# Adaptive modulation ahead of a float32 projection: scale before shift, weights stationary, ten tiles normalised early

**Profiler page.** The page is one execution under the profiler, slowest core; times in us unless marked ns, Lnnn a source line. Parts: engine busy times, 40 slices in busy tenths (PEclk is TensorE's granted clock), DMA queues, the critical chain, the costliest instruction groups (busy, mean ns, idle before and its releaser), DMA issues. The chain is left out here.

```text
span 2281.2 us, 33235 instructions
## 1 busy us (share of the span) xinstructions
PE 2183.4 (96%) x13671; PEld 2096.2 (92%) x13671; DVE 1143.3 (50%) x1646; ACT 785.9 (34%) x1357; POOL 88.6 (4%) x42
## 2 busy tenths in 40 slices
PE   7999999979998999999999999999999999989995
PEld 3999877979998999999999999988999999979995
DVE  4778464662127444544411222237888888873222
ACT  4511133141114111211222243346666666662110
POOL 0000000000000112112100000000000000000000
PEclk9999999989998999999999999999999999999997
DMA  8355343582215544665622644342444443215224
GB/s 325 134 171 181 126 156 115 212 337 87 84 52 194 144 140 120 198 152 138 164 88 78 238 160 153 135 185 107 158 157 158 157 157 149 98 63 188 87 70 187
DMA packets 104018, 342.20 MB, mean 150 GB/s; under 512 B 12512, under 2 KB 39264, under 8 KB 93664
## 3 DMA queue, kind: packets, MB, share of 16 engines
q1 hardware_dynamic: 103904, 340.60, 43.4%
HBM read 225.70 MB, written 114.82 MB: 149 GB/s over the span
## 5 line engine op out<-in xcount | busy, mean ns | idle before, releaser
L819 PE MATMUL p_ps<-p_h_hi,p_w_hi 128*128 128x384 f32 x1152 | 268.5, 336 | 9.3 <-DVE p_h_lo L997 4.7
L819 PE MATMUL p_ps<-p_h_hi,p_w_lo 128*128 128x384 f32 x1152 | 268.0, 335 | 0.0
L819 PE MATMUL p_ps<-p_h_lo,p_w_hi 128*128 128x384 f32 x1152 | 268.0, 335 | 0.0
L819 PEld LDWEIGHTS p_ps<-p_h_hi,p_w_hi 128*128 128x128 f32 x1152 | 207.0, 189 | 10.0 <-issue 9.9
L819 PEld LDWEIGHTS p_ps<-p_h_lo,p_w_hi 128*128 128x128 f32 x1152 | 207.0, 189 | 0.0
L819 PEld LDWEIGHTS p_ps<-p_h_hi,p_w_lo 128*128 128x128 f32 x1152 | 206.8, 189 | 0.0
L1702 PE MATMUL o_ps<-o_y_hi,o_w_hi 128*128 128x384 f32 x768 | 176.9, 338 | 19.6 <-DVE o_w_lo L1750 16.8
L1998 PE MATMUL a_ps<-a_v_hi,a_at_hi 128*128 128x256 f32 x576 | 174.2, 302 | 4.1 <-DVE a_g L2155 4.1
L2041 ACT ACTIVATE a_e<-a_ps,a_nmax 128x1152 f32<-128x1152 f32 x127 | 155.3, 1223 | 62.2 <-DVE a_nmax L2102 62.2
L1702 PE MATMUL o_ps<-o_y_lo,o_w_hi 128*128 128x384 f32 x768 | 175.7, 336 | 0.0
L1702 PE MATMUL o_ps<-o_y_hi,o_w_lo 128*128 128x384 f32 x768 | 175.3, 336 | 0.0
(11 more groups left out here) (275 smaller groups left out, 4204.9 us busy)
## 6 DMA issues: line engine op xcount, KB each, us to landing
p_w_raw<-w_in_dram SPq DMA_DIRECT2D x32, 1024.0 KB, 6.6
g_wada<-w_ada_dram SPq DMA_DIRECT2D x16, 1024.0 KB, 6.6
f_w_raw<-w_u_dram SPq DMA_DIRECT2D x32, 512.0 KB, 4.2
o_w_raw<-w_out_dram SPq DMA_DIRECT2D x32, 512.0 KB, 4.2
g_dram<-g_stage SPq DMA_DIRECT2D x16, 576.0 KB, 3.2
f_g<-g_dram SPq DMA_DIRECT2D x8, 1152.0 KB, 7.8
y_dram<-f_y SPq DMA_DIRECT2D x8, 1152.0 KB, 5.3
x_dram<-o_x_new SPq DMA_DIRECT2D x16, 576.0 KB, 5.0
```

The lines of the kernel that those rows point to most:

```text
L819: return pe.matmul(ps[:, 4 * b + c, 0:CH], a, x[:, c * CH:(c + 1) * CH], start=(d == 0 and j == 0), stop=(d == DT - 1 and j == 2))
```

**Starting point.**

| what | us |
|---|---|
| median of 3 runs | 2281.64 |
| lowest, highest | 2281.51, 2283.21 |
| the profiled execution's own time | 2283.02 |
| its span in the trace | 2281.2 |
| TensorE busy (share of the span) | 2183.4 (96%) |
| VectorE busy | 1143.3 (50%) |
| ScalarE busy | 785.9 (34%) |

**Computes.**

```python
m = silu(cond) @ w_ada[0] + b_ada[0]        # cond: one vector for latents, one for context tokens
shift, scale, gate = split(m, 3)            # 1,024 columns each
h = rms_norm(x, norm_g[0]) * (1 + scale) + shift
u, g = split(h @ w_in_fourier[0], 2)        # the g half is projected in this stage, then silu
```

**Change tried.** The modulation of layer 0 is loaded in two parts: all scale halves, interleaved with the tiles of `x`, and then all shift halves. Each part is formed with a 128 x 128 block of `w_ada` as the stationary operand and the two conditioning vectors as the two streamed columns, so that the result lies in columns at once; the copies to `rows` and the sixteen transposes go. The sums of squares, the spread of the inverse root mean square and the scale part of the modulation stand between or ahead of the shift products, and VectorE normalises ten tiles (`AHEAD`) before it takes the shift; after that the two kinds of step alternate at a distance of ten. ScalarE's exponential for lambda moves behind the 24 steps, the first split of the projection weights behind the spread, and the loads of layer 1's modulation start after the shift products.

```diff
--- before.py
+++ after.py
@@ -192,7 +192,6 @@
 
         wada0 = at("wada0", [P, DT, 2 * D], 0)
         sq = at("sq", [P, 2, T], 65536)
-        rows = at("rows", [2, 2 * D], 74752)
         h_hi = at("h_hi", [P, DT, T], 0, F32R)
         wada = at("wada", [P, 2, 2 * D], 36992)
         h_lo = at("h_lo", [P, DT, T], 53376, F32R)
@@ -207,17 +206,15 @@
         first = sh.ss[:, 0:2 * 514].rearrange("p (a b) -> p a b", b=514)
         rest = at("rest", [P, 2, SLOTS - 512], 149024)
         weighed = at("weighed", [P, 2, 2 * D], 189376)
-        NQ = 2 * D // BANK
         ps = ctx.enter_context(nc.psum_tensor("g_ps", [P, 8, BANK], F32))
-        TURNED, LAM, SUMS, SPREAD = 4, 5, 7, (5, 6, 7)
+        SCALE, SHIFT, LAM, SUMS, SPREAD = 0, 4, 3, 7, (5, 6, 7)
 
         cond_in, small_in = sem("cond_in"), sem("small_in")
-        wada0_in = [sem(f"wada0_in{k}") for k in range(DT)]
+        scale_in = [sem(f"scale_in{k}") for k in range(DT)]
+        shift_in = [sem(f"shift_in{k}") for k in range(DT)]
         x_tile_in = [sem(f"x_in{k}") for k in range(DT)]
         silu_done = sem("silu_done")
         mod_mm = sem("mod_mm")
-        row_out = sem("row_out")
-        mod_turned = sem("mod_turned")
         mod_biased = sem("mod_biased")
         mod_ready = sem("mod_ready")
         ones_set = sem("ones_set")
@@ -249,6 +246,7 @@
 
         HALF_ROWS = [(), (0, 1, 2), (3, 4, 5), (6, 7), (8, 9), (10, 11, 12), (13, 14, 15), ()]
         FOLDS = [(), (), (0,), (1, 2, 3), (4,), (5,), (6,), (7,)]
+        AHEAD = 10
         SUM_UNITS = (4, 7)
         PER = DT
         GROUPS = len(SUM_UNITS) * PER
@@ -268,14 +266,16 @@
         @block.sync
         def _(sp):
             sp.dma_start(cnd[:], cond).then_inc(cond_in, 16)
-            sp.dma_start(wada0[:, 0, :], w_ada[0, 0][:, 0:2 * D]).then_inc(wada0_in[0], 16)
+            sp.dma_start(wada0[:, 0, D:2 * D], w_ada[0, 0][:, D:2 * D]).then_inc(scale_in[0], 16)
             sp.dma_start(x[:, 0, 0:T], x_in[0]).then_inc(x_tile_in[0], 16)
             for dst, src in ((lam4, lam_in), (sh.subln, subln), (sh.final_g, final_g), (sh.ident, ident),
                              (sh.bias, b_ada), (sh.norm_g, norm_g)):
                 sp.dma_start(dst[:], src).then_inc(small_in, 16)
             for k in range(1, DT):
-                sp.dma_start(wada0[:, k, :], w_ada[0, k][:, 0:2 * D]).then_inc(wada0_in[k], 16)
                 sp.dma_start(x[:, k, 0:T], x_in[k]).then_inc(x_tile_in[k], 16)
+                sp.dma_start(wada0[:, k, D:2 * D], w_ada[0, k][:, D:2 * D]).then_inc(scale_in[k], 16)
+            for k in range(DT):
+                sp.dma_start(wada0[:, k, 0:D], w_ada[0, k][:, 0:D]).then_inc(shift_in[k], 16)
             for s in range(2):
                 sp.dma_start(w_raw[:, s, :], w_src[s]).then_inc(raw_in[s], 16)
 
@@ -287,7 +287,7 @@
                     sp.dma_start(wada[:, s, 0:D], w_ada[1, row][:, 2 * D:3 * D]).then_inc(wada_in[s], 16)
                     sp.dma_start(wada[:, s, D:2 * D], w_ada[0, row][:, 2 * D:3 * D]).then_inc(wada_in[s], 16)
 
-            sp.wait_ge(mod_mm, 1)
+            sp.wait_ge(mod_mm, 2)
             for r in range(2):
                 load_wada(r)
             for n in range(H):
@@ -310,38 +310,43 @@
         def _(pe):
             pe.wait_ge(ones_set, 2)
             pe.wait_ge(silu_done, 1)
-            for k in range(DT):
-                pe.wait_ge(wada0_in[k], 16)
-                for q in range(NQ):
-                    mm = pe.matmul(ps[0:2, q, :], sh.cond[:, k, :], wada0[:, k, q * BANK:(q + 1) * BANK],
-                                   start=(k == 0), stop=(k == DT - 1))
+
+            def modulate(k, bank, columns):
+                for j in range(DT):
+                    mm = pe.matmul(ps[:, bank, 2 * j:2 * j + 2], wada0[:, k, columns + j * P:columns + (j + 1) * P],
+                                   sh.cond[:, k, :], start=(k == 0 and j == 0), stop=(k == DT - 1), skip_group_check=True)
                 if k == DT - 1:
                     mm.then_inc(mod_mm, 1)
+
+            for k in range(DT):
+                pe.wait_ge(scale_in[k], 16)
+                modulate(k, SCALE, D)
                 if k == 2:
                     pe.wait_ge(lam_prod, 1)
                     pe.matmul(ps[:, LAM, 0:2], sh.ones[:, :], lam2[:, :], start=True, stop=True).then_inc(lam_mm, 1)
-
-            pe.wait_ge(ss_step, DT)
-            for t in range(TT):
-                mm = pe.matmul(ps[:, SUMS, t:t + 1], sh.ss[:, t * P:(t + 1) * P], sh.ones[:, 0:1],
-                               start=(t == 0), stop=True, skip_group_check=True)
-            mm.then_inc(rms_summed, 1)
-            for j in range(2 * DT):
-                if j * P % BANK == 0:
-                    pe.wait_ge(row_out, j * P // BANK + 1)
-                mm = pe.transpose(ps[:, TURNED, 2 * j:2 * j + 2], rows[:, j * P:(j + 1) * P], sh.ident[0:2, 0:2])
-            mm.then_inc(mod_turned, 1)
-            pe.wait_ge(rms_inverted, 1)
-            pe.wait_ge(lam_exp, 1)
-            for t in range(TT):
-                c, m = t // NCH, t % NCH
-                mm = pe.transpose(ps[:, SPREAD[c], m * P:(m + 1) * P], sh.rms[:, t:t + 1].to_broadcast([P, P]), sh.ident[:, :])
-                if m == NCH - 1:
-                    mm.then_inc(rms_spread, 1)
+            for k in range(DT):
+                pe.wait_ge(shift_in[k], 16)
+                modulate(k, SHIFT, 0)
+                if k == 0:
+                    pe.wait_ge(ss_step, DT)
+                    for t in range(TT):
+                        mm = pe.matmul(ps[:, SUMS, t:t + 1], sh.ss[:, t * P:(t + 1) * P], sh.ones[:, 0:1],
+                                       start=(t == 0), stop=True, skip_group_check=True)
+                    mm.then_inc(rms_summed, 1)
+                if k == 2:
+                    pe.wait_ge(rms_inverted, 1)
+                    for t in range(TT):
+                        c, m = t // NCH, t % NCH
+                        mm = pe.transpose(ps[:, SPREAD[c], m * P:(m + 1) * P], sh.rms[:, t:t + 1].to_broadcast([P, P]),
+                                          sh.ident[:, :])
+                        if m == NCH - 1:
+                            mm.then_inc(rms_spread, 1)
 
             def turn_sums(group):
                 if group % PER == 0:
                     pe.wait_ge(weighed_done, DT * (group // PER) + DT)
+                if group == 0:
+                    pe.wait_ge(lam_exp, 1)
                 if group >= 2:
                     pe.wait_ge(summed, group - 1)
                 for m in range(4):
@@ -358,8 +363,7 @@
                 return passes(w_hi[:, s, d, cols], w_lo[:, s, d, cols], h_hi[:, d, :], h_lo[:, d, :])
 
             pe.wait_ge(rms_done, NCH)
-            pe.wait_ge(row_out, NQ)
-            pe.wait_ge(mod_ready, 1)
+            pe.wait_ge(mod_ready, 2)
             pe.wait_ge(lo_ready[0], 1)
             for k, (c, d) in enumerate(STEPS):
                 pe.wait_ge(h_lo_done, k + 1)
@@ -391,22 +395,20 @@
                 if k >= 2:
                     act.wait_ge(ss_step, k - 1)
                 act.activation(sq[:, k % 2, :], x[:, k, 0:T], ACT.Square).then_inc(sq_done, 1)
-            act.wait_ge(lam_mm, 1)
-            act.activation(elam[:, :], ps[:, LAM, 0:2], ACT.Exp).then_inc(lam_exp, 1)
-
             def split_hi(n):
                 act.wait_ge(raw_in[n % 2], 16 * (n // 2) + 16)
                 if n >= 2:
                     act.wait_ge(proj_done, 2 * (n - 1))
                 act.copy(w_hi[:, n % 2].rearrange("p d c -> p (d c)"), w_raw[:, n % 2, :]).then_inc(hi_ready[n % 2], 1)
 
-            split_hi(0)
             act.wait_ge(rms_summed, 1)
             act.activation(sh.rms[:, :], ps[:, SUMS, 0:TT], ACT.Sqrt, bias=sh.eps[:, 0:1],
                            scale=1.0 / D).then_inc(rms_rooted, 1)
             for c in range(NCH):
                 act.wait_ge(rms_spread, c + 1)
                 act.copy(sh.ss[:, c * CH:(c + 1) * CH], ps[:, SPREAD[c], 0:CH]).then_inc(rms_done, 1)
+            split_hi(0)
+            act.wait_ge(mod_ready, 2)
             for k, (c, d) in enumerate(STEPS):
                 act.wait_ge(t_done, k + 1)
                 for tok, m in PIECES[c]:
@@ -414,6 +416,8 @@
                 op.then_inc(h_hi_done, 1)
                 if k == DT:
                     split_hi(1)
+            act.wait_ge(lam_mm, 1)
+            act.activation(elam[:, :], ps[:, LAM, 0:2], ACT.Exp).then_inc(lam_exp, 1)
 
             for n in range(H):
                 if 1 <= n < H - 1:
@@ -443,8 +447,11 @@
                     dve.wait_ge(ss_step, k)
                     dve.tensor_tensor(sh.ss[:, :], sh.ss[:, :], sq[:, k % 2, :], ALU.add).then_inc(ss_step, 1)
             dve.wait_ge(mod_mm, 1)
-            for q in range(NQ):
-                dve.tensor_copy(rows[:, q * BANK:(q + 1) * BANK], ps[0:2, q, :]).then_inc(row_out, 1)
+            sc = sh.mod[:, 0, DT:2 * DT, :]
+            dve.tensor_tensor(sc, ps[:, SCALE, 0:2 * DT].rearrange("p (j c) -> p j c", c=2),
```

(26 more changed lines are left out.)

**Outcome.** New time over old: 1.0076, so slower.

The changed kernel takes 2299.55 us (median of 4, 2297.54 to 2301.45), the kernel before beside it 2282.43 us (2281.51 to 2283.63). The ratio is 1.0076, with a 95% interval of 1.0064 to 1.0088: 17.1 us slower. The profiled execution took 2297.54 us, its span is 2295.8 us.

A forecast was written before the change was run, and what follows sets the result against it. Loads set the pace until the first projection product, TensorE nearly throughout afterwards. That product 23.6 us later, less 1.7 won back in the first unit, gave net +22 us: 2303 us, range 2294 to 2308.

The forecast's parts named there:

- The clock step: Layer 0 modulation, ahead of the first projection product: without wide products, half clock from start to shift, 0.22 us a pass.
- Its rival: Modulation: weight loads hold full clock, 1.9 us per half, first product at 51 us, kernel 2280 us; faster 0.04, same 0.09.
- The size of the modulation: First stage: 16 passes a half, 3.5 us each half; first projection product at about 72.3 us, 23.6 later.
- the sum: First stage: scale halves until 36.5 us, eight shift halves 27.8, sums 4.0, spread 2.2, together 70.5 us.
- The win in the first unit: First projection unit: ten tiles normalised ahead cut 29.2 us to 27.5, 1.7 won back.
- the reading of VectorE as the brake: First projection unit: VectorE in the way after half clock ends at about 54.6 us; part of the 29.2 us unit.
- the step that what delays the first product reaches the end: Whole kernel after the first product: TensorE-bound, 96% busy, so the delay less the unit's win reaches the end, net +22 us.

**Why the forecast of the first stage came out, and where it missed.**

**The main cause.** The loss of 17.1 us comes from the stationary weights. With them, each 128 x 128 block of the modulation weights is loaded into TensorE for two streamed columns: 256 passes, which took 0.213 us each, about 55 us in all, before the first projection product. The kernel before did the same sums in 64 passes of 512 streamed columns, in step with the loads. With the stationary weights put alone into the kernel before, it took 2302.90 us where it had taken 2282.11 (+20.8); with the rest of the change kept and the rows of 512 columns put back, 2281.25 us (ratio 0.9997, 0.9988 to 1.0007). The later shift loads and the ten tiles ahead together make no difference to the whole time that is clear of noise.

**The clock step held.** The forecast said that without wide products in front TensorE would stay at half clock through the modulation, since in the kernel before the clock had fallen behind a run of small passes, and another stage's small passes had run at 0.50. Its rival, that the weight loads would hold the clock at full, falls. The durations agree with the forecast: the nine sums took 3.98 us after the change and 2.17 before it, and the first projection products started every 0.32 us until 75.8 us. In an execution with wide products added, the same small pass took 0.106 us at full clock and 0.205 at half. So half clock about doubles the price, and it is the clock that makes the form dear: as an estimate, 256 passes at 0.106 us would be 27 us, and 64 wide passes as in the kernel before, at 0.45 us each (3.60 us for eight), 29 us. No kernel that kept the new form and held the full clock all through was run, so what it would take in all is not shown.

The forecast's evidence for that step was mixed. The trace of the kernel before has these stretches (columns as above): the sums of the first stage, the fall of the clock, and the sums of the next projection stage.

```profile
39.97:42.14 2.17, 2.17 (x19) 2.15 (x20) 2.17 (x4) 2.15 (x3) 0.00 (x0) 1.00 0.80 249
44.40:44.60 0.20, 0.00 (x0) 0.00 (x0) 0.20 (x3) 0.00 (x0) 0.00 (x0) 1.00 0.97 410
44.60:44.70 0.10, 0.03 (x1) 0.03 (x1) 0.07 (x3) 0.00 (x0) 0.00 (x0) 0.54 0.77 328
683.44:687.41 3.97, 3.97 (x18) 3.89 (x18) 0.00 (x0) 1.28 (x1) 0.00 (x0) 0.50 0.80 254
```

The same 18 passes took 2.17 us beside 1.00 and 3.97 beside 0.50. But the clock still read 1.00 after the small passes had ended at 43.2 us. It fell at about 44.6 us, when TensorE had stood idle for most of the 1.46 us before the products of this row.

```profile
44.67 2.18 PE L338 MATMUL g_ps<-ident,rms 128*128 128x128 f32 x9 [1.46 <-DVE rms L457]
```

Before the sums at 683.44 us it had stood idle for 5.37 us.

The execution with wide products added shows a fall without a pause: there the granted clock fell from 1.00 to 0.50 at about 24.1 us while TensorE was busy all the time. In the changed kernel the clock was not lost in the modulation; it never came up, through 57 us of work without a pause (11.32 to 68.8 us).

The durations were the better witness of the clock here: the column of the changed kernel prints 1.00 over the first 75 us, in which the nine sums took 3.98 us and the projection's first products started 0.32 us apart, against 0.17 to 0.18 later.

**The size of the modulation was close.** The forecast put the first product at 72.3 us, and it came at 70.49. A half, the 16 passes of the scale or the shift part of one row of weights, was put at about 3.5 us and took 3.41: the 15 halves behind the second load were 52.3 us in the sum and 51.2 in the trace, and that load came at 11.32 us and not at 12. The sum's 27.8 us for the eight shift halves does not follow from its own 0.22 us a pass, which gives 28.2.

**The win in the first unit was mis-sized.** Ten tiles normalised ahead were to win 1.7 us in the first projection unit, by taking VectorE out of the way. The unit took 28.7 us (70.49 to 99.22) where it had taken 29.3 (48.68 to 77.94): 0.5 us. The step that failed is the reading of VectorE as the brake. The row of the kernel before for 58 to 66 us (length, busy time of PE, PEld, DVE, ACT and POOL with instructions, clock, DMA share, GB/s) shows it:

```profile
58.00:66.00 8.00, 8.00 (x48) 8.00 (x47) 7.59 (x16) 4.77 (x9) 0.00 (x0) 1.00 0.00 0
```

VectorE is busy nearly all the time, but TensorE works for all of the 8.00 us without a gap, its products 0.17 to 0.18 us apart. It had started the unit at half clock (granted clock 0.50 from 50 to 54 us), lagged behind VectorE from there, and caught up only at the end (last lower half done at 75.7 us, last products at 77.1). Ten tiles ahead of a TensorE that lagged won little here, 0.5 us at most. A wait of 0.79 us follows the unit in both kernels.

Most of the 0.5 us is the clock and not the tiles. In the kernel before 17 products of the unit started 0.32 us apart and one 0.30 before the clock rose, at about 54.8 us (the forecast read 54.6); in the changed kernel it was 15 and one of 0.23, against 0.175 at full clock. As an estimate from these figures, that is 0.4 us. The only place where TensorE was late on the tiles in the kernel before, two starts 0.24 and 0.28 us apart from 74.54 us on, gives the other 0.2. Why the clock rose after fewer products is not shown. In the execution with wide products added it was seven and one of 0.24, and the unit took 27.6 us.

**The end came lower than the stage.** The delay at the second unit was 21.3 us, close to the forecast of 22, with some luck: the first product came 1.8 us earlier than forecast, and the unit won 1.2 us less. The forecast carried the 22 us to the end, 2303 us; the kernel took 2299.55, and the medians differ by 17.1 us. So the largest miss is the step that what delays the first product reaches the end: of 21.3 us at the second unit 17.1 are left. In the two profiled executions, which differ by 14.6 us, the attention stage loses less on a wait for one gate tile (1.0 us instead of 4.1) and the final norm ends 2.3 us sooner behind its sums. That wait was 4.7 us in the profiled execution with the stationary weights alone, 4.3 in the one with wide products added and 1.5 in the one with the rows put back, so it moves from kernel to kernel, whichever way the modulation is formed. Whether the change causes the shorter wait, through the times at which transfers start, was not tried and stays open.

**What to carry to other kernels.**

At full clock the two forms cost TensorE nearly the same here (0.106 us a block and pass with the weights stationary, 0.45 us for the four blocks of a 512-column pass), but the clock came up behind the wide form (3.60 us for eight passes from 12.80 us on in the kernel before) and not behind the small one through 57 us, and the small one paid 0.213. So before small products are placed ahead of everything else with nothing wide in front of them, price them at the lower clock. Dropped transposes and copies are worth only what they cost on the path, here about 2 us: from the end of the last modulation product to the first projection product it took 1.7 us without them (68.8 to 70.49) and 3.8 us in the kernel with the rows put back (47.2 to 50.98).

**What the runs showed of the hardware.**

- The granted clock read 1.00 at the start of a program while the engine ran at half: in the changed kernel for the first 75 us, told by products that start 0.32 us apart and later 0.17. Products of equal shape in the two stretches told the clock where the column did not.
- An engine that was busy all the time still lost its clock. With one 512-column product behind every 16 small passes and no pause, the granted clock fell from 1.00 to 0.50 at about 24.1 us, after five such products in a row (8.79 to 15.69 us) with small passes of 0.106 us behind them. It rose again about 65 us and fell again at about 68.5 us.
